# Three residual buffers, later layer 1 stages and a 4 + 3 split of PSUM banks in a two-layer hybrid trunk

### What does this kernel compute?

```python
def trunk(x, p, pos, ab_state, cd_state, prm):
    ...
    for i in range(DEPTH):
        j = i // 2
        hn = rmsnorm(h, prm['norm_mix'][i])
        if i % 2 == 0:
            out, *st = ab_mixer(hn, pos, conv_s[j], C_s[j], n_s[j], m_s[j], ret_s[j],
        ...
        else:
            out, *st = cd_mixer(hn, lb_all[i], hgrn_s[j], s5r_s[j], s5i_s[j],
        ...
        h = h + out
        hn = rmsnorm(h, prm['norm_ff'][i])
        h = h + jnp.matmul(jnp.square(jax.nn.relu(jnp.matmul(hn, prm['w_ff1'][i]))), prm['w_ff2'][i])
        gate = jax.nn.sigmoid(jnp.matmul(rmsnorm(h, prm['norm_ple'][i]), prm['w_ple_gate'][i]))
        h = h + gate * jnp.matmul(p[i], prm['w_ple_proj'][i])
    y = rmsnorm(h, prm['norm_final'])
```

### What was edited?

The order of the phases is held once, in `FLOW`: (2,0) now comes before (0,1). The third block has 384 tokens and the fourth 512. There are three residual buffers, the third of 384 columns; the inputs of blocks 0, 2 and 4 are loaded straight into their residual buffer and are read there by the mixer, with no second load. The mixer weight groups 3, 4 and 5 of block 0 go through the dense ring, which is loaded from the start. Four groups are cast straight to `wb` in phase 0 and eight of layer 1 in the dense part of (1,0), each issued when a named step of TensorE is done. The dense lane has four PSUM banks instead of three, the mixer lane three instead of four. The scratch for GpSimd's DMA descriptors is set to 4096 bytes. All strings of `ORDER` are new (left out here).

```diff
-SBS = [(0, 512, False), (512, 512, False), (1024, 512, False), (1536, 384, False), (1920, 128, True)]
+SBS = [(0, 512, False), (512, 512, False), (1024, 384, False), (1408, 512, False), (1920, 128, True)]
...
-EARLY = range(RING["D"], RING["D"] + 8)
+AHEAD0 = (('f2', 0, 5), ('f2', 0, 7), ('pg', 0, 0), ('pg', 0, 1))
+AHEAD1 = (('f1', 1, 1), ('f1', 1, 3), ('f2', 1, 1), ('f2', 1, 3), ('f1', 1, 5), ('f1', 1, 7), ('f2', 1, 5), ('f2', 1, 7))
+LENT = (("m", 3), ("m", 4), ("m", 5))
 ENDN = (64, 48, 16)
+FLOW = [(0, 0), (1, 0), (2, 0), (0, 1), (1, 1), (3, 0), (2, 1), (4, 0), (3, 1), (4, 1)]
...
-LANES = "DMQHefbc"
+LANES = "DMQHefbck"
...
-    out += [(("rq", b, c), 3.4 * f, (("m", 4 + c // 4),)) for c in range(8)]
+    for c in range(8):
+        out += [(("rq", b, c), 3.4 * f, (("m", 4 + c // 4),))]
+        if b == 0 and c < len(AHEAD0):
+            out += [(("pc", AHEAD0[c], "rq", b, c), 0.0, ())]
...
-        out += [(("f1", b, L, hf, j), 2.1 * f, (("f1", L, hf * 4 + j // 4),)) for j in range(16)]
+        for j in range(16):
+            out += [(("f1", b, L, hf, j), 2.1 * f, (("f1", L, hf * 4 + j // 4),))]
+            k = 4 * hf + j // 4
+            if (b, L) == (1, 0) and j % 4 == 3 and k < len(AHEAD1):
+                out += [(("pc", AHEAD1[k], "f1", b, L, hf, j), 0.0, ())]
         out += [(("f2", b, L, hf, c), 4.2 * f, (("f2", L, hf * 4 + c // 2),)) for c in range(8)]
...
         out += [(("nf", b), 1.0, ())]
-        if b + 2 < NB:
-            out += [(("hx", b + 2), 0.0, ())]
+        if b == 0:
+            out += [(("hx", 3), 0.0, ())]
...
+def ring_of(lane, name, b):
+    return "D" if b == 0 and name in LENT else lane
+
+
+def cast_ahead(name, b):
+    return b == 0 and name in AHEAD0 + AHEAD1
+
+
+def written(name, b):
+    return b == 0 and name[0] != "s5" and not cast_ahead(name, b)
+
...
-    order_d = [(0, 0), (1, 0), (0, 1), (2, 0), (1, 1), (3, 0), (2, 1), (4, 0), (3, 1), (4, 1)]
-    order_m = [(0, 0), (1, 0), (0, 1), (2, 0), (1, 1), (3, 0), (2, 1), (4, 0), (3, 1), (4, 1)]
     flat = []
     for ph in range(11):
-        d = dense(*order_d[ph - 1]) if ph > 0 else []
+        d = dense(*FLOW[ph - 1]) if ph > 0 else []
         m = []
         if ph < 10:
-            b, L = order_m[ph]
+            b, L = FLOW[ph]
             m = mixer_a(b) if L == 0 else mixer_c(b)
         q = tables(ph) if ph < 2 else []
...
-    for pos, (X, step, used) in enumerate(flat):
+    for pos, (lane, step, used) in enumerate(flat):
         for name in used:
+            X = ring_of(lane, name, step[1])
             k = current.get(name)
             if k is None or step[1] != k[1]:
                 i = len(seq[X])
                 seq[X].append((name, step[1]))
                 current[name] = (i, step[1])
                 begun[(X, i)] = pos
-            last[(X, current[name][0])] = pos
+            last[(ring_of(lane, name, step[1]), current[name][0])] = pos
...
-    steps = [("hx", 0)]
+    steps = []
     steps += [("ld", "M", i) for i in range(RING["M"])]
-    before, early = {}, list(EARLY)
+    steps += [("ld", "D", i) for i in range(RING["D"])]
+    before = {}
     for (X, i), pos in begun.items():
-        if seq[X][i][1] == 0 and seq[X][i][0][0] != "s5" and not (X == "D" and i in EARLY):
+        if written(*seq[X][i]):
             before.setdefault(pos, []).append((X, i))
     for pos, (X, step, used) in enumerate(flat):
         for x in sorted(before.get(pos, ())):
@@ -309,10 +331,6 @@
         steps.append(step)
         for x in sorted(after.get(pos, ())):
             steps.append(("ld",) + x)
-            if x[0] == "M" and len(early) > 0:
-                steps += [("pc", early.pop(0)) for _ in range(min(2, len(early)))]
-        if step == ("mp", 0, 7):
-            steps += [("ld", "D", i) for i in range(RING["D"])]
...
-    nc = bass.Bass("TRN2", target_bir_lowering=False)
+    nc = bass.Bass("TRN2", target_bir_lowering=False, dynamic_dma_scratch_size=4096)
...
-        early_cast = [counter("ec%d" % i, 16) for i in range(2)]
-        x_in, hx_in = [counter("x_in%d" % i, 16) for i in range(2)], [counter("hx_in%d" % i, 16) for i in range(2)]
+        early_cast = {name: counter("ec_%s%d%d" % name, 16) for name in AHEAD0 + AHEAD1}
+        x_in, hx_in = [[counter("x_in%d%d" % (i, j), 16) for i in range(2)] for j in range(3)], counter("hx_in", 16)
...
-        h = [sb_("h%d" % i, [128, 8, TM]) for i in range(2)]
+        h = [sb_("h%d" % i, [128, 8, n]) for i, n in enumerate((512, 512, 384))]
...
-        pd = [st.enter_context(nc.psum_tensor("pd%d" % i, [128, 512], F32)) for i in range(3)]
+        pd = [st.enter_context(nc.psum_tensor("pd%d" % i, [128, 512], F32)) for i in range(4)]
         pn = st.enter_context(nc.psum_tensor("pn", [128, 512], F32))
-        pm = [st.enter_context(nc.psum_tensor("pm%d" % i, [128, 512], F32)) for i in range(4)]
+        pm = [st.enter_context(nc.psum_tensor("pm%d" % i, [128, 512], F32)) for i in range(3)]
...
+        def xin(b):
+            return xf if b in (1, 3) else h[b % 3]
...
-            ringD, ringM = Ring("D", 3), Ring("M", 4)
+            ringD, ringM = Ring("D", 4), Ring("M", 3)
...
-                    dve.wait_ge(*at("hx", b))
+                    if b in (1, 3):
+                        dve.wait_ge(*at("hx", b))
+                    else:
+                        yield
+                        dve.wait_ge(*at("x", b, 0))
+                        dve.wait_ge(*at("x", b, 1))
...
                 if b == 1:
                     sp.wait_ge(*at("kT", 0, "r"))
-                elif b > 1:
-                    yield
-                    sp.wait_ge(*at("Y", b - 2, 3))
-                    sp.wait_ge(*at("ze", b - 2))
+                elif b == 3:
+                    yield
+                    sp.wait_ge(*at("Y", 1, 3))
+                    sp.wait_ge(*at("ze", 1))
+                elif b == 4:
+                    for k in range(4):
+                        yield
+                        sp.wait_ge(*at("y_out", 1, k))
                 for i in range(2):
-                    sp.dma_start(out=xf[:, 4 * i:4 * i + 4, 0:NT], in_=D["xT"][512 * i:512 * i + 512, tok0:tok0 + NT].rearrange("(c p) t -> p c t", p=128)).then_inc(*x_in[i].up())
-                    mark(x_in[i], "x", b, i)
+                    sp.dma_start(out=xin(b)[:, 4 * i:4 * i + 4, 0:NT], in_=D["xT"][512 * i:512 * i + 512, tok0:tok0 + NT].rearrange("(c p) t -> p c t", p=128)).then_inc(*x_in[b % 3][i].up())
+                    mark(x_in[b % 3][i], "x", b, i)
 
...
                 tok0, NP, has_s, NT = sizes(b)
-                if b == 1:
-                    for k in range(4):
-                        yield
-                        sp.wait_ge(*at("rows", k))
-                elif b > 1:
-                    for k in range(4):
-                        yield
-                        sp.wait_ge(*at("y_out", b - 2, k))
-                sp.dma_start(out=h[b % 2][:, :, 0:NT], in_=D["xT"][:, tok0:tok0 + NT].rearrange("(c p) t -> p c t", p=128)).then_inc(*hx_in[b % 2].up())
-                mark(hx_in[b % 2], "hx", b)
+                for k in range(4):
+                    yield
+                    sp.wait_ge(*(at("rows", k) if b == 1 else at("y_out", 0, k)))
+                sp.dma_start(out=h[b % 3][:, :, 0:NT], in_=D["xT"][:, tok0:tok0 + NT].rearrange("(c p) t -> p c t", p=128)).then_inc(*hx_in.up())
+                mark(hx_in, "hx", b)
 
             def ld(X, i):
                 name, b = seq[X][i]
-                if b == 0 and name[0] != "s5" and not (X == "D" and i in EARLY):
+                if written(name, b):
                     return
                 if i >= RING[X]:
                     sp.wait_ge(*at("wfree", X, i - RING[X]))
-                    if written(X, i - RING[X]):
+                    if written(*seq[X][i - RING[X]]):
                         yield
                         sp.wait_ge(*at("wo", X, i - RING[X]))
...
-                if b > 0 or name[0] == "s5" or X == "D" and i in EARLY:
+                if not written(name, b):
                     return
                 if i >= RING[X]:
                     pool.wait_ge(*at("wfree", X, i - RING[X]))
-                    if written(X, i - RING[X]):
+                    if written(*seq[X][i - RING[X]]):
                         yield
                         pool.wait_ge(*at("wo", X, i - RING[X]))
                 n = SLOTS[name]
                 pool.dma_start(out=wr[X][i % RING[X]][:, 0:n], in_=D["wf"][ROW[name]][:, 0:n]).then_inc(*w_cast[X][i % RING[X]].up())
                 mark(w_cast[X][i % RING[X]], "w", X, i)
 
-            def pc(i):
-                name, b = seq["D"][i]
+            def pc(name, *pace):
                 n = SLOTS[name]
-                pool.dma_start(out=wb[ROW[name]][:, 0:n], in_=D["wf"][ROW[name]][:, 0:n]).then_inc(*early_cast[i % 2].up())
-                mark(early_cast[i % 2], "wo", "D", i)
+                pool.wait_ge(*at(*pace))
```

(72 more changed lines are left out.)

14 lines of the change are left out of this document (7 added, 7 removed).

### What did one profiled run look like?

One profiled execution on the slowest core, in us unless ns is written; L12 is line 12 of the kernel. 1 busy time (PEld: TensorE's weight loads), 2 busy tenths in 40 slices (PEclk: granted clock), 3 DMA queues, 4 the chain that ended last, 5 costly groups with the idle time before them and its releaser, 6 DMA issues.

```text
span 2408.1 us, 38385 instructions; the slowest of 8 cores (2361.9 to 2408.1 us)
## 1 busy us (share of the span) xinstructions
PE 1957.3 (81%) x11356; PEld 1030.7 (43%) x11356; DVE 1533.0 (64%) x3139; ACT 990.4 (41%) x1767; POOL 229.2 (10%) x253
## 2 busy tenths in 40 slices
...
GB/s 189 217 148 154 102 108 131 183 113 237 162 166 179 232 201 217 239 189 139 216 217 109 135 164 132 187 243 209 97 227 224 240 197 241 248 204 235 233 239 189
DMA packets 130628, 451.07 MB, mean 187 GB/s; under 512 B 50432, under 2 KB 70016, under 8 KB 83584
## 3 DMA queue, kind: packets, MB, share of 16 engines
...
## 4 chain that ended last, share of the span: by engine, by line
PE 52%; DVE 20%; DMA 13%; issue 9%; ACT 4%; SPq 2%; DVEq 1%; ACTq 0%; POOLq 0%
PE pd L552 20%; PE pd L816 15%; PE pm L619 5%; PE pm L552 4%; DVE FR L1398 3%; DMA wb<-wD 2%; DMA wM<-wb 2%; DMA h<-xT 2%; DMA wD<-wf 2%; DMA wD<-wb 1%; DVE FR L1585 1%; PE pn L564 1%; DVE hnM L1504 1%; DVE tD L1398 1%; SPq L2227 1%
## 5 line engine op out<-in xcount | busy, mean ns | idle before, releaser
L552 PE MATMUL pd<-hnD,wD 128*128 128x512 bf16 (+2 forms) x3040 | 614.7, 357 | 33.0 <-ACT rr L1259 12.6
L816 PE MATMUL pd<-hid,wD 128*128 128x512 bf16 (+2 forms) x2560 | 516.2, 358 | 13.2 <-DMA wD<-wb 6.0
L552 PEld LDWEIGHTS pd<-hnD,wD 128*128 128x128 bf16 x3040 | 297.9, 100 | 309.8 <-issue 98.9
L816 PEld LDWEIGHTS pd<-hid,wD 128*128 128x128 bf16 x2560 | 253.7, 100 | 242.7 <-issue 63.3
L1259 ACT ACTIVATE rr<-pd 128x512 bf16<-128x512 f32 (+2 forms) x320 | 167.3, 531 | 263.9 <-PE pd L552 212.1
L552 PE MATMUL pm<-hnM,wM 128*128 128x512 bf16 (+2 forms) x1120 | 232.6, 363 | 36.9 <-DVE hnM L1504 14.5
L619 PE MATMUL pm<-wM,hnM 128*128 128x512 bf16 x816 | 199.7, 395 | 71.2 <-DMA wM<-wf 48.7
L1398 DVE TENSOR_TENSOR tD<-pd,rsD 128x512 f32<-128x512 f32 (+2 forms) x240 | 146.3, 612 | 139.0 <-PE pd L816 109.8
L1242 ACT ACTIVATE sqD<-h 128x512 bf16<-128x512 f32 (+2 forms) x200 | 113.4, 569 | 272.1 <-DVE h L1402 156.4
L1398 DVE TENSOR_TENSOR hid<-rr 128x512 bf16<-128x512 bf16 (+2 forms) x160 | 67.6, 423 | 175.9 <-ACT rr L1259 175.7
L552 PEld LDWEIGHTS pm<-hnM,wM 128*128 128x128 bf16 x1120 | 111.5, 101 | 148.8 <-issue 62.4
...
## 6 DMA issues: line engine op xcount, KB each, us to landing
wD<-wb SPq DMA_DIRECT2D x168, 1024.0 KB, 6.0
wM<-wb SPq DMA_DIRECT2D x82, 1024.0 KB, 7.3
wD<-wf POOLq DMA_DIRECT2D x32, 1024.0 KB, 14.6
wb<-wD SPq DMA_DIRECT2D x32, 1024.0 KB, 13.0
wM<-wf POOLq DMA_DIRECT2D x13, 1024.0 KB, 26.5
wb<-wM SPq DMA_DIRECT2D x13, 1024.0 KB, 32.1
wb<-wf POOLq DMA_DIRECT2D x8, 1024.0 KB, 47.8
FR<-xT SPq DMA_DIRECT2D x6, 1024.0 KB, 18.2
```

Source lines behind the costliest of these rows:

```text
L552: mm = pe.matmul(ps[0:m, 0:n], w[:, k, o:o + m], src[:, k, so:so + n], start=(k == 0), stop=(k == nk - 1))
L816: mm = pe.matmul(ps[:, 0:n], w[:, k, :], hid[:, k, 0:n], start=(k == 0), stop=(k == 15))
```

### How long did it take before?

| | |
|---|---|
| median time of 3 runs | 2391.96 us (2390.71 to 2396.93) |
| profiled execution, its own time | 2409.67 us |
| span of its slowest core (3) / of the fastest | 2408.1 us / 2361.9 us |
| granted TensorE clock, core 3 | 0.909 |
| PE busy | 1957.3 us (81%) |
| DVE busy | 1533.0 us (64%) |
| ACT busy | 990.4 us (41%) |
| POOL busy | 229.2 us (10%) |
| chain that ended last, by engine | PE 52%, DVE 20%, DMA 13%, issue 9%, ACT 4% |
| PE busy in 0 to 100, 100 to 200, 200 to 300 us | 38.49, 37.06, 54.99 us |
| PE busy in 500 to 600, 800 to 900 us | 72.67, 80.75 us |
| DMA share in 0 to 100, 100 to 200, 200 to 300 us | 1.02, 0.98, 0.45 |

### Did it help?

The edit cost 1.9% of the run time.

The changed kernel takes 2438.14 us (median of 4 runs, 2436.02 to 2500.23), the kernel before 2391.34 us (4 runs, 2388.23 to 2396.93). The ratio is 1.019, 95% interval 1.0164 to 1.0216: slower by 47 us, where 2347 us was predicted, and outside the predicted range. (The 2500.23 us are an execution in which one die of the chip had a granted clock of 0.87 and the other 0.92; medians count such executions, ratios leave them out.)

The account below looks back on a forecast made before the run. TensorE bounds most of the kernel, but the DMA engines are full for 200 us of the first 300 us. Gains of 30 + 12 + 8 - 5 = 45 us give 2347 us, range 2300 to 2392 us.

Parts of the forecast that it names:

- 30 of the 48.2 us of weight waits at the start: Start of block 0's mixer: dropping a second load and casting four groups ahead, not eight, returns 30 of 48.2 us.
- The tables on VectorE: At the start: table work on VectorE delays the head scaling by 21.7 us, expected to stay.
- 12 us near 577 us: Block 1's residual load: fewer transfers and a layer 1 mixer independent of the dense part just ended may save 12 us.
- 8 us from casting layer 1 ahead: From 856 us, cast and write-back alternate; casting eight layer 1 groups ahead may save 8 of 19 us idle.
- 5 us lost to direct casts that meet dense loads: From 900 us on: direct casts now meet dense loads, a loss put at 5 us.
- Banks and the phases from 900 us on at 0: From 900 us: phase order as before, blocks swapped; four dense banks ease waits, three mixer banks tighten others, sum 0.
- The way to the other side: Mixer bank waits of 25 us, and small scratch holding up GpSimd's first phase: 2417 us; chance of slower 0.11.

### Why was the prediction wrong?

The prediction expected 2347 us for the changed kernel; it took 2438 us against 2391 us before. The main cause of the loss is the order in which TensorE, ScalarE and VectorE take their steps between 200 and 640 us, in the strings that came with the change. With nothing but these orders made anew in that stretch the changed kernel took 2400.6 us, a ratio of 1.0002 (0.9984 to 1.0019) to the kernel before: by the ratios 44 of the 47 us are back. The same treatment of the kernel before gave it only 10 us (2388.0 us, ratio 0.9956). So some 34 us of the difference between the two kernels go with the order that came with the change, and some 11 us stay with both stretches remade. These 11 us, and the place where they are lost, are open: from 640 to 1000 us TensorE is busy for 312.7 us in the changed kernel and 312.2 us with the remade stretch, against 334.4 us before (medians of the cores), and neither the orders nor the structure was varied there.

Point by point:

- **30 of the 48.2 us of weight waits at the start come back.** The mechanism was right and stronger than put: the wait disappeared, and the mixer of block 0 ended at 226 us, 42 us earlier. The time did not come back, though. TensorE was 17 us ahead in busy time at 227 us (98.8 against 81.4 us) and 10 us behind by 327 us (144.5 against 154.3 us). The step that failed is the one from a removed wait to an earlier end: behind it stood the opening of the next block's mixer, a chain of short steps through VectorE and ScalarE (waits of 7.8, 14.7 and 7.3 us), which before ran beside the output projection. Over the first 330 us TensorE's waits on VectorE grew from 107 to 157 us, by as much as the wait for weights had taken. With little but that opening at hand TensorE is busy for 46 of 100 us, and for 44 of 100 us with the remade stretch; so this piece was not won back by the order that was tried, and both keep the opening in front; whether another order could is open.
- **The tables on VectorE, which delay the head scaling by 21.7 us, stay.** That delay stayed: it is 19.6 us after. But the tables themselves were moved. They are eight rounds that alternate between VectorE and GpSimd. Before, seven of GpSimd's waits on VectorE's step add up to 80 us, the longest 35.1 us; after, eight add up to 252.8 us, the longest 100.9 us, since the step stands late in VectorE's string. The last round begins at 630 us against 554 us, in the remade order at 590 us. The wait of 100.9 us alone cost nothing that shows: it is 97.9 us in the remade kernel, and the time is back. The crowding of the later rounds into the first dense pass goes along with the loss; that it is a cause by itself wasn't isolated.
- **12 us near 577 us, where the chain passes through the load of block 1's residual, 27.6 us behind a write-back of 23.2 us.** The load fell to 14.3 us in the chain, behind a write-back of 3.1 us. But a new wait stands 60 us later: 14.7 us for a mixer weight whose load took 32.46 us in the chain (17.3 us of wait in the remade kernel). So another transfer took the place of the first; what the term was worth by itself isn't shown.
- **8 us from casting layer 1 ahead, and 5 us lost to direct casts that meet dense loads.** The gain was over-sized. All of PE's waits on `wD<-wf` were 4.2 us before and are 2.6 us after, at any place of the kernel. The 14.1 us seen in the chain was a transfer's duration, not a wait of TensorE. The loss doesn't show either: TensorE's waits on dense loads, `wD<-wb`, are 6.7 us before and 8.2 us after.
- **Banks and the phases from 900 us on at 0.** Of the banks it is shown only that, with the strings of one greedy rule made for each, four dense and three mixer banks were 14 us faster than three and four (2457.7 and 2472.1 us). Of the phases the prediction had the place wrong: two dense passes are exchanged up to 1277 us before and 1304 us after, and only from there on is the order the same.
- **The way to the other side.** The result lies on that side, but neither of the two reasons given is borne out. Three mixer banks and the small scratch are both still in the changed kernel that took 2400.6 us with a remade stretch. The small descriptor scratch put alone into the kernel before left the casting loads at 14.0 us (14.6 us before) and the time at 2382.2 and 2387.0 us, against 2382.8 to 2396.2 us. The sum of that passage is off too: the start's 30 us lost and 25 us of bank waits on top of 2347 us make 2402 us, and 2417 us is reached only if the other gains are dropped as well.
- **What was left out.** The prediction costed waits on transfers and took the order of steps for neutral, although all strings were new. It counted no possible loss for them, and that term, put at nothing without a reason, measured 44 us in one stretch. So the range closed at 2392 us.

Is the changed structure better under orders as good? Not as far as this shows. With the stretch remade in both, it is still 1.0002 against 0.9956, some 11 us slower, with intervals that just don't meet; the wait for the mixer weight behind 640 us (17.3 us on the slowest core, 8.8 to 20.0 us by core) is one candidate, which is argued and not tried. Whole sets of strings give no verdict on it: by a greedy rule the changed structure was 111 us faster (2457.7 against 2569.3 us), by exchanging steps along all five strings 75 us slower (2504.4 against 2429.2 us).
